# Gathering an expert's token rows with fp32 products in place of three bf16 parts

### What does this kernel compute?

```python
def moe_ffn(h, w_router, b_router, w1, b1, w2, b2):
    logits = (xt @ w_router) + b_router
    top_vals, top_idx = lax.top_k(logits, TOP_K)          # 4 of 32 experts for each token
    gates = softmax(top_vals)
    ...
    def expert_block(args):                               # rows of one expert
        xb, e = args
        hb = xb @ w1[e] + b1[e]                           # 1024 x 2048
        x_glu = minimum(hb[:, ::2], 7); x_lin = clip(hb[:, 1::2], -7, 7)
        act = x_glu * sigmoid(1.702 * x_glu) * (x_lin + 1)
        return act @ w2[e] + b2[e]                        # 1024 x 1024
    ...                                                   # added to the tokens' rows, times the gates
x = x + moe_ffn(rms_norm(x, ln2), ...)
```

### Which lines change?

The scaled rows stay whole in fp32 (`g.xl` holds all four quarters), the split into three parts is gone, and the selection matrix is fp32. The gather of a block is 16 fp32 products instead of 48 bf16 ones. The roots are gathered from one fp32 column in place of three bf16 ones, and VectorE copies the one column out instead of summing three.

```diff
--- before.py
+++ after.py
@@ -324,16 +324,15 @@
     g.sq = gflat[:, 4096:5120]
     g.prow = gflat[0:NROWS, 5120:5248]
 
-    parts, xl, xlT, g.b2raw, b1T, posj, gate, chosen, gateT, hot, selg, g.selT, sel, g.squares, rest, x_cols, acts = \
-        parts_of(area, parts=3072, xl=1024, xlT=1024, b2=1024, b1T=512, posj=256, gate=256, chosen=192, gateT=256,
-                 hot=256, selg=256, selT=256, sel=64, squares=256, rest=512, x_cols=512, acts=512)
-    g.xn_parts = [cut(parts[:, 1024 * n:1024 * n + 1024].bitcast(BF16), i=NT) for n in range(3)]
-    g.xl = xl.rearrange("p (q i n) -> p q i n", q=2, i=NT)
+    xl, _, xlT, g.b2raw, b1T, posj, gate, chosen, gateT, hot, selg, g.selT, sel, g.squares, x_cols, acts = \
+        parts_of(area, xl=2048, spare=2048, xlT=1024, b2=1024, b1T=512, posj=256, gate=256, chosen=192, gateT=256,
+                 hot=256, selg=256, selT=256, sel=128, squares=256, x_cols=512, acts=512)
+    g.xl = cut(xl, i=NT)
     g.xlT = xlT.rearrange("p (q k n) -> p q k n", q=2, k=2)
     g.b1T, g.posj, g.gate, g.chosen = cut(b1T, e=E), cut(posj, i=NT), cut(gate, i=NT), cut(chosen, i=NT)
     g.gateT = gateT[0:E, :]
     g.hot = hot.rearrange("p (i k e) -> p i k e", i=NT, k=TOPK)
-    g.selg, g.sel, g.xn_rest = cut(selg, i=NT), cut(sel.bitcast(BF16), i=NT), cut(rest, i=NT)
+    g.selg, g.sel = cut(selg, i=NT), cut(sel, i=NT)
     g.x_cols, g.acts = cut(x_cols, k=KD), acts.rearrange("p (h t n) -> p h t n", h=2, t=2)
     g.b1raw = [y0, y_rwkv]
     hsb, hb, hg, hs = parts_of(g.hT.rearrange("p k n -> p (k n)"), hsb=1024, hb=512, hg=256, hs=256)
@@ -1235,8 +1234,6 @@
                              small[:, 64:80].rearrange("p (i e) -> p i e", i=NT),
                              small[:, 80:96].rearrange("p (i e) -> p i e", i=NT), small[:, 96:128])
     rsc, brow = small[:, 192:224], small[:, 224:256]
-    root_parts = small[:, 128:132].bitcast(BF16).rearrange("p (i n) -> p i n", i=NT)
-    root_rest = small[:, 132:134]
     slot_root = small[:, 134:135]
     R = E * (NJ - 1)
     H_BANK, Y_BANK, PLACE_BANK = (4, 5), 6, 7
@@ -1331,14 +1328,6 @@
         tt, ts, stt = nc.vector.tensor_tensor, nc.vector.tensor_scalar, nc.vector.scalar_tensor_tensor
         copy = nc.vector.tensor_copy
 
-        def splits(q):
-
-            c = slice(q * CW, (q + 1) * CW)
-            xl = g.xl[:, q % 2]
-            p0, p1, p2 = (part[:, :, c] for part in g.xn_parts)
-            return (lambda: copy(p0, xl), lambda: tt(g.xn_rest, xl, p0, ALU.subtract),
-                    lambda: copy(p1, g.xn_rest), lambda: tt(p2, g.xn_rest, p1, ALU.subtract))
-
         dve.wait_ge(sem("ln2_in"), 16)
         for q in range(4):
             dve.wait_ge(sem("out_done"), q + 1)
@@ -1346,21 +1335,13 @@
             tt(x[:, :, c], x[:, :, c], bank(q % 2).rearrange("p (i n) -> p i n", i=2), ALU.add) \
                 .then_inc(sem("x2_set"), 1)
             dve.wait_ge(sem("x2_set"), q + 1)
-            if q >= 2:
-                dve.wait_ge(sem("xl_turned"), q - 1)
             pairs = lambda v: v.rearrange("p i (m k) -> p i k m", k=2)
-            tt(g.xl[:, q % 2].rearrange("p i (k m) -> p i k m", k=2), pairs(x[:, :, c]),
+            tt(g.xl[:, :, c].rearrange("p i (k m) -> p i k m", k=2), pairs(x[:, :, c]),
                pairs(g.ln2_row[:, c].unsqueeze(1).broadcast_to([P, NT, CW])), ALU.mult).then_inc(sem("xl_set"), 1)
             dve.wait_ge(sem("xl_set"), q + 1)
-            if q < 3:
-                for step in splits(q):
-                    own.link(step())
-        steps = splits(3)
-        own.link(steps[0]())
         dve.wait_ge(sem("squares_set"), 1)
         nc.vector.tensor_reduce(out=g.stat[:, 0:2], in_=g.stat[:, 32:40].rearrange("p (i q) -> p i q", i=NT),
                                 axis=AX, op=ALU.add).then_inc(sem("squares_summed"), 1)
-        own.link(steps[1]())
         dve.wait_ge(sem("root2_set"), 1)
         own.link(nc.vector.reciprocal(g.stat[:, 8:10], g.stat[:, 4:6]))
 
@@ -1387,8 +1368,6 @@
         nc.vector.tensor_reduce(out=by_j(g.chosen)[:, :, 0], in_=g.hot.rearrange("p i k e -> p i e k"),
                                 axis=AX, op=ALU.add).then_inc(sem("chosen_set"), 1)
         ts(g.stat[:, 20:22].unsqueeze(2), top8[:, :, 0:1], -1.0, None, ALU.mult).then_inc(sem("top_set"), 1)
-        own.link(steps[2]())
-        own.link(steps[3]())
 
         dve.wait_ge(sem("chosen_set"), 1)
         dve.wait_ge(sem("pos_done"), 1)
@@ -1412,11 +1391,6 @@
 
         select(0)
 
-        own.link(copy(root_parts[:, :, 0:1], g.stat[:, 8:10].unsqueeze(2)))
-        own.link(tt(root_rest.unsqueeze(2), g.stat[:, 8:10].unsqueeze(2), root_parts[:, :, 0:1], ALU.subtract))
-        own.link(copy(root_parts[:, :, 1:2], root_rest.unsqueeze(2)))
-        tt(root_parts[:, :, 2:3], root_rest.unsqueeze(2), root_parts[:, :, 1:2], ALU.subtract) \
-            .then_inc(sem("root_parts_set"), 1)
         copy(by_j(g.chosen)[:, :, 1:NJ - 1], by_j(g.chosen)[:, :, 0:1].broadcast_to([P, NT, NJ - 2, E])) \
             .then_inc(sem("chosen_copied"), 1)
         dve.wait_ge(sem("top_exp"), 1)
@@ -1443,7 +1417,7 @@
 
         def slot_roots():
 
-            nc.vector.tensor_reduce(out=slot_root, in_=bank(ROOT_BANK)[:, 0:3], axis=AX, op=ALU.add) \
+            copy(slot_root, bank(ROOT_BANK)[:, 0:1]) \
                 .then_inc(sem("slot_roots_set"), 1)
 
         dve.wait_ge(sem("counted"), 1)
@@ -1580,7 +1554,7 @@
             for kk in range(2):
                 for i in range(NT):
                     ins = tr(bank(2 + q % 2)[:, kk * SEQ + i * P:kk * SEQ + (i + 1) * P],
-                             g.xl[:, q % 2, i, kk * P:(kk + 1) * P], ident)
+                             g.xl[:, i, q * CW + kk * P:q * CW + (kk + 1) * P], ident)
             ins.then_inc(sem("xl_turned"), 1)
 
         def route_quarter(q):
@@ -1615,17 +1589,16 @@
         def gather():
 
             for k in range(KD):
-                for n, src in enumerate(g.xn_parts):
-                    for i in range(NT):
-                        ins = mm(bank(GATHER_BANK)[:, k * CAP:(k + 1) * CAP], src[:, i, k * P:(k + 1) * P],
-                                 g.sel[:, i, :], start=(n == 0 and i == 0), stop=(n == 2 and i == NT - 1))
+                for i in range(NT):
+                    ins = mm(bank(GATHER_BANK)[:, k * CAP:(k + 1) * CAP], g.xl[:, i, k * P:(k + 1) * P],
+                             g.sel[:, i, :], start=(i == 0), stop=(i == NT - 1))
             ins.then_inc(sem("gathered"), 1)
 
         def gather_roots():
 
             for gr in range(2):
                 for i in range(NT):
-                    ins = mm(bank(ROOT_BANK)[CAP * gr:CAP * gr + CAP, 0:3], g.sel[:, i, :], root_parts[:, i, 0:3],
+                    ins = mm(bank(ROOT_BANK)[CAP * gr:CAP * gr + CAP, 0:1], g.sel[:, i, :], g.stat[:, 8 + i:9 + i],
                              start=(i == 0), stop=(i == NT - 1))
             return ins
 
@@ -1704,7 +1677,6 @@
                 ins = tr(bank(7)[:, n * E:(n + 1) * E], g.b1raw[h][0:E, at:at + 8 * P - 7:8], ident[0:E, 0:E])
                 if n == 15:
                     ins.then_inc(sem("b1_turned"), 1)
-            pe.wait_ge(sem("root_parts_set"), 1)
             pe.wait_ge(sem("chosen_copied"), 1)
             gather_roots()
             mm(bank(6)[0:R, 200:201], first, g.ones[:, 0:1], start=True, stop=False)
```

### What does the profiler show before the change?

The page is one execution under the profiler, slowest core; times in us unless marked ns, Lnnn a source line. Parts: engine busy times, 40 slices in busy tenths (PEclk is TensorE's granted clock), DMA queues, the critical chain, the costliest instruction groups (busy, mean ns, idle before and its releaser), DMA issues.

```text
span 1429.3 us, 21346 instructions
## 1 busy us (share of the span) xinstructions
PE 1316.5 (92%) x8985; PEld 712.1 (50%) x8985; DVE 359.3 (25%) x832; ACT 302.3 (21%) x494; POOL 29.4 (2%) x62
## 2 busy tenths in 40 slices
PE   7999999999988899999999999999999989998997
PEld 6887877788767733333333333333333333333332
DVE  3336854423343411121112111111111111111211
ACT  2131122421100211221122112211321131112221
POOL 4001000000000000000000000000000000000000
PEclk9999999999978999999999999999999999999999
DMA  8534331112109379999999999999999999999996
GB/s 285 191 118 148 118 118 59 60 61 91 61 30 384 135 301 426 429 427 426 428 428 428 428 428 428 428 429 428 428 428 429 428 428 428 429 428 428 428 428 257
DMA packets 71502, 453.27 MB, mean 317 GB/s; under 512 B 4168, under 2 KB 43164, under 8 KB 46876
## 3 DMA queue, kind: packets, MB, share of 16 engines
q1 hardware_dynamic: 70700, 450.91, 77.0%
q0 software_dynamic: 704, 1.61, 0.3%
q10 hardware_dynamic: 48, 0.01, 0.0%
HBM read 451.46 MB, written 1.05 MB: 317 GB/s over the span
## 4 chain that ended last, share of the span: by engine, by line
PE 80%; DMA 10%; issue 4%; DVE 3%; ACT 2%; POOL 0%; ACTq 0%; DVEq 0%; SPq 0%; POOLq 0%
PE banks L1651 25%; PE banks L1664 14%; PE banks L914 8%; PE banks L973 6%; DMA arena<-w 5%; DMA shared_arena<-w 5%; PE banks L1639 4%; PE banks L1620 3%; PE banks L1674 3%; PE banks L912 2%; PE banks L1208 2%; PE banks L1095 2%; PE banks L1060 1%; ACT arena L1547 1%; PE banks L1185 1%
## 5 line engine op out<-in xcount | busy, mean ns | idle before, releaser
L1651 PE MATMUL banks<-shared_arena 128*64 128x512 f32 x1280 | 294.3, 608 | 3.2 <-DMA shared_arena<-w 2.5
L1472 DVE TENSOR_TENSOR arena<-banks,shared_arena 128x512 f32<-128x512 f32 x64 | 44.0, 687 | 740.8 <-PE banks L1674 740.8
L1651 PEld LDWEIGHTS banks<-shared_arena 128*64 128x64 f32 x1280 | 90.1, 137 | 196.2 <-issue 187.7
L1651 PE MATMUL banks<-arena,shared_arena 128*64 128x512 f32 x768 | 171.6, 595 | 3.1 <-DMA arena<-w 3.1
L1664 PE MATMUL banks<-shared_arena 128*64 128x512 f32 x640 | 146.2, 597 | 16.7 <-DVE arena L1446 11.1
L1547 ACT ACT_TABLE_LOAD x32 | 41.1, 1283 | 482.8 <-PE banks L1651 482.8
L1651 PEld LDWEIGHTS banks<-arena,shared_arena 128*64 128x64 f32 x768 | 53.3, 137 | 117.0 <-issue 109.2
L914 PE MATMUL banks<-arena 128*128 128x256 f32 x480 | 106.6, 384 | 1.2 <-DMA arena<-w_in 1.2
L914 PEld LDWEIGHTS banks<-arena 128*128 128x128 f32 x480 | 92.5, 193 | 16.2 <-issue 2.0
L973 PE MATMUL banks<-arena 128*128 128x256 f32 x384 | 92.5, 386 | 0.8 <-ACT shared_arena L812 0.8
L1664 PE MATMUL banks<-arena,shared_arena 128*64 128x512 f32 x384 | 87.7, 598 | 5.2 <-DVE arena L1446 5.2
(11 more groups left out here) (322 smaller groups left out, 1143.5 us busy)
## 6 DMA issues: line engine op xcount, KB each, us to landing
shared_arena<-w SPq DMA_DIRECT2D x120, 2048.0 KB, 25.0
arena<-w SPq DMA_DIRECT2D x72, 2048.0 KB, 25.4
arena<-w_in SPq DMA_DIRECT2D x30, 1024.0 KB, 5.2
arena<-w_mem_kv SPq DMA_DIRECT2D x4, 1024.0 KB, 5.0
arena<-w_out SPq DMA_DIRECT2D x4, 1024.0 KB, 5.1
arena<-p_mem SPq DMA_DIRECT2D x2, 1024.0 KB, 5.2
arena<-p_rwkv SPq DMA_DIRECT2D x2, 1024.0 KB, 4.9
arena<-x SPq DMA_DIRECT2D x2, 512.0 KB, 4.2
```

The costliest lines, as they stand in the source:

```text
L1472: tt(cut(g.hb.rearrange("p a n -> p (a n)"), k=8), cut(bank(TURN_BANK[h]), k=8), bias.unsqueeze(2).broadcast_to([P, 8, CAP]), ALU.add).the ...
L1651: ins = mm(bank(H_BANK[h])[CAP * gr:CAP * gr + CAP, :], g.x_cols[:, k, :], w[:, k % 2, h, gr], start=(k == 0), stop=(k == KD - 1))
```

### How long did it take before?

| | |
|---|---|
| median of 3 runs | 1432.29 us |
| profiled execution: its own time | 1431.18 us |
| profiled execution: span of the core | 1429.3 us |
| PE busy (matmuls) | 1316.5 us, 92% |
| DVE busy | 359.3 us, 25% |
| ACT busy | 302.3 us, 21% |
| moved by DMA | 453.27 MB, of them 192 weight chunks of 2048 KB |
| 540 to 1090 us: granted TensorE clock, DMA | 1.00, 428 GB/s |
| 1100 to 1410 us: granted TensorE clock, DMA | 1.00, 428 GB/s |
| 491.2 to 494.1 us (first gather): granted clock, PE busy | 0.50, 2.74 us |

### Did it help?

The kernel now needs 4.5% more time.

| | before | changed |
|---|---|---|
| median time | 1432.45 us (4 runs, 1431.11 to 1433.42) | 1496.69 us (4 runs, 1491.11 to 1503.25) |
| ratio to before | | 1.0451, 95% interval 1.0406 to 1.0496 |
| profiled execution: its own time | 1431.18 us | 1498.52 us |
| span of the core | 1429.3 us | 1496.6 us |
| matmul instructions on TensorE (PE) | 8985 | 8589 |

The kernel is 64 us slower, with 396 matmul instructions fewer and 9 us less work on VectorE. Two rows of the table give the direction: PE's busy time grows by 71.5 us, and the loads move fewer bytes a second at the same clock.

What follows compares the result with a forecast made beforehand. Experts' stage bound by TensorE for 23 blocks, then weight loads for 8. With TensorE setting the end, 11.3 us for 31 blocks plus 1.3 for the first gather less 0.2 gave 12.4: 1444.7 us, predicted as 1444.5, range 1437 to 1457.

Steps and rivals of the forecast that it cites:

- the price of an fp32 product: In each block's gather: 16 fp32 products starting every 0.13 us take 2.1 us, 0.5 more than today's 1.60.
- the load sets the pace: In fp32 products with 128-wide stationary operands, the weight load sets the start interval: 0.13 us estimated with 64 moving columns.
- The gather's length counts in full: In every block the gather stands in TensorE's own order, so its growth lengthens the block, 28.46 to 29.06 us with roots.
- The weight loads as a floor, and what it swallows: Last 8 blocks wait for loads, 29.39 us each; rival: 0.2 us a block or less is swallowed, 1432 us (within 0.2%: 0.09).
- VectorE's savings ahead of the experts: Ahead of the experts' stage, the removed VectorE work takes 0.2 us off the path.
- The first gather at half clock: The very first gather, at clock 0.50, grows from 2.74 us to about 4: 1.3 us more.

### Why was the prediction wrong: a price read for half a product?

The kernel is 4.5% slower (1496.69 against 1432.45 us) because its gather takes 3.52 us a block on TensorE in place of 1.44, on the path that sets the end. The direction was forecast, the size was not: 1444.5 us, at most 1457.

**The step that failed: the price of an fp32 product.** The prediction had fp32 products start every 0.13 us, so that the gather's 16 products take 2.1 us; they took 3.68, 0.22 us each. A block was forecast to grow by 0.6 us to 29.06 and grew to 30.74, and 31 x 1.68 = 52 us is the size of the whole miss (1496.69 against 1444.5). The 0.13 us came from two short rows of the profile, 8 instructions for the router in 1.03 us and 8 for the turning of the hidden rows in 1.33 us, and each was counted as eight products. The source has four of each: both stand in a loop of two by two. A row counts instructions, and an fp32 product is two, each with its own stationary load, so 16 products are 32 instructions, at 0.110 us each 3.52 us.

**A second slip in the same step ran the other way.** The length of a short row also holds the last instruction's own run, here some 0.28 us. The router's row fits 7 x 0.110 + 0.28 = 1.05 us (measured 1.03), and the gather's 31 x 0.110 + 0.28 = 3.69 (measured 3.68). Counted as 32 instructions at 0.13 us the gather would have been forecast at 4.2 us, which is too long.

**What sets the 0.110 us.** The load of a 128-wide fp32 operand. With 32 moving columns in place of 64 the gather still took 3.49 us where the clock stayed up, in place of 3.52; with a 64-wide stationary operand it took 2.01 us (0.063 an instruction). The bf16 gather had more instructions, 48, but they start every 0.030 us (1.44 / 48). So the change traded 48 loads at 0.030 for 32 at 0.110. That the load sets the pace was said in the prediction, and is right.

The Trainium skill bears on it in two places. The Trainium skill, "TensorE: Matmul & The Clock Gate", section "LDWEIGHTS (loading the stationary operand)", has a load's time go by its columns, as columns / 1.2 in ns: by that, as an estimate, 107 ns for 128 and 53 for 64. In the runs the instructions started 110 and 63 ns apart, which agrees at 128 and is a little more at 64; the profile's row gives a single 128-wide load 197 ns, as it overlaps others. The section "Weight-path perf modes — Fast Weight Load (FWL) and DoubleRow" of the same page of the Trainium skill says that the fast weight load is on for 128 weights of a type other than FP32. The traces are in line with it: at the same width bf16 instructions start 30 ns apart and fp32 ones 110.

**The gather's length counts in full: right.** 2.08 us more for the rows and 0.18 for the roots (forecast 0.1) make 2.26 us, and the block grew from 28.46 to 30.74. With only half of the fp32 products the gather took 1.73 us, a block 29.15 us, and the kernel 1444.1 us against 1427.37 for the kernel before on the same chip. That is 16.7 us more for a block near the 29.06 us of the prediction, which had 12.2 us more for it.

**The weight loads as a floor, and what it swallows: right.** Before, TensorE's blocks of 28.46 us ran 0.93 us ahead of the loads' 29.39, used up the loads' lead after 23 blocks, and waited in the last 8. With the bf16 gather cut to a third the time did not move (ratio 0.9992, 0.9970 to 1.0015), so the loads are the floor. Because of their lead the floor under the 31 blocks is 889.6 us, 28.70 us a block, and not 29.39: with half of the fp32 products, at 29.15 us a block, TensorE never waited for a load and the kernel was slower all the same. The change goes from that floor to 31 x 30.74 = 952.8 us. Of the 31 x 2.26 = 70 us that it adds, the former wait for weights gives back 889.6 - 31 x 28.46, some 7 us, as the prediction's sum had it.

**VectorE's savings ahead of the experts: almost nothing, as forecast.** The prediction counted 0.2 us. From the end of the last projection to the first gather it was 9.80 us before and 9.76 after. The splitting filled times in which VectorE waited for TensorE.

**The first gather at half clock: too small for the same reason.** Forecast about 4 us, measured 7.10 in place of 2.76; and the low clock lasted on into the next products, where the first chunk of `up` took 6.67 us at a granted clock of 0.54 in place of 3.89 us at 1.00. That is 7.1 us together, of which 5.2 do not show in the time, since in this execution the first gather began that much sooner, after a mixer with a higher granted clock in its last part (0.84 against 0.73 from 400 to 430 us), which the change does not touch. That most of it was offset in these executions is luck. The last gather, behind the 31 blocks, added 2.0 us more, for which the prediction had no term.

**Was it the length alone?** A bf16 gather stretched to 3.60 us by doing 72 products again took 952.5 us for 31 blocks once 23 us are taken off that it lost at the turns of TensorE's loop, against 952.8 in the changed kernel beside it (1495.09 us). With these turns its time was 1515.27 us, so the two kernels agree block by block and not as wholes, and the 23 us are read from one trace. As far as that goes, nothing is left that fp32 data or the new layout would have to explain; the loads' 409 GB/s in place of 428 follow from the longer block (12.58 MB in 30.74 us), and are no cause.

### What carries over to other kernels?

Before a row's price is used for a new operation, divide its count by the products that the source has there: an fp32 product is two instructions with two stationary loads, and with few moving columns (32 and 64 in these runs) it costs the loads alone, here 0.22 us against 0.09 us for three bf16 products on the same operands. Fewer products is not less time. And where two engines run a few per cent apart, reckon the end of each one's work over the whole loop, with the lead that one has. Here the loads allowed no end before 889.6 us, 28.70 us a block. Below that a change is swallowed (cutting two thirds of the gather gained nothing); above it every microsecond counts once a block, even at 29.15 us, which is still under the 29.39 us that a block's loads take.

### What did the runs show of the hardware that was not expected?

- With 32 moving columns in the fp32 gather instead of 64, the granted clock fell in or behind the gather in block after block. In one of them TensorE had been idle for some 1.2 us, had turned the hidden rows in 1.33 us and been busy with loads and short products for 3.49 us; then the first chunk of `down` took 6.42 us in place of 3.65, at a granted clock of 0.56, mostly the lower of its two levels. The kernel took 1592 us, in its one execution. The changed kernel, with 64 columns, kept 1.00 in the loop from 540 to 1410 us; with only 8 of the 16 products three blocks in 31 had a dip to 0.90 to 0.95 and were 1.6 to 3.1 us longer. "Less work in the same instructions" was here the slowest variant of all; why the clock fell is open.
- TensorE's instruction stream has a cost beyond its execution: with 72 instructions more in each block (288 in each turn of the loop), a turn brought a pause of 2 to 3 us, and behind four of the six a granted clock of 0.66 to 0.70 for the next chunk of `up` (1.00 behind the other two), 23 us in all. That the pauses are waits for instructions is inferred from the bytes of the queue that brings them, 1.64 MB in place of 0.67.
